# 32 adaLN weight units computed beside queries, keys and values, from a ring of their own

### What does this kernel compute?

```python
(s1, a1, g1, s2, a2, g2) = silu(c) @ w_ada + b_ada          # 9 rows of c; w_ada 1024 x 6144
h  = RMSNorm(x) * (1 + a1) + s1
[q | k | v | hc | B | C | ga | gb] = h @ w_in
att  = stick-breaking attention (prompt, and samples over their cached pages)
conv = B * dwconv3_causal(C * hc)
mix  = (sigmoid(ga) * (att @ w_att_out) + sigmoid(gb) * (conv @ w_conv_out)) @ w_o
x  = x + g1 * mix
x  = x + g2 * (relu((RMSNorm(x) * (1 + a2) + s2) @ w_mlp1)**2 @ w_mlp2)
```

### What was edited?

AdaLN units 16 to 47 leave the ring `raw` and the ticks. They are loaded into two buffers of their own, `ada_raw`, which lie on the first two buffers' worth of the (not yet used) page ring, and are computed after the dense groups of queries and keys (one after each of groups 4 to 23) and of values (12 units over 9 groups). A unit's turn and addition follow the products of the unit after it. The dense groups of that stage rotate over four banks instead of six, as banks 4 and 5 now serve the adaLN units. The first page load waits for all 48 units.

```diff
-        a6 = (0, 1, 2, 3, 4, 5)
+        a4 = (0, 1, 2, 3)
...
-        if k % 3 != 0 and n < 48:
-            ADA_AT[k] = n
-            ADA_TURN_AT[k + 1] = n
-            n += 1
...
+for _n in range(16, 48):
+    ADA_AT.setdefault(_n - 12 if _n < 36 else 24 + (_n - 36) * 9 // 12, []).append(_n)
+ADA_GROUP = {n: g for g in ADA_AT for n in ADA_AT[g]}
...
+def first_load_order():
+    out = []
+    for i in range(2, RAW_OF["dense", 14]):
+        out.append((PLAN.free_at(i - NRAW) if i >= NRAW else -1, 1, i))
+    for n in range(16, 48):
+        out.append((ADA_GROUP[n - 2] if n >= 18 else -1, 0, n))
+    return sorted(out)
...
+        ada_raw = [put(f"ada_raw{s}", [P, 1024], F32, at=ring_at + 4096 * s) for s in (0, 1)]
...
+        ada_ps, turn_ps = bank[5][:, 0:P], bank[4][:, 0:16]
...
+            def load_ada(n):
+                sp.wait_ge(S["ada_done"], n - 1 if n >= 18 else n - 5)
+                sp.dma_start(ada_raw[n % 2][:, :], a["weights"][W_ADA + n]).then_inc(S[f"ada_raw_in{n % 2}"], 16)
...
-                    sp.wait_ge(S["ada_done"], 16)
+                    sp.wait_ge(S["ada_done"], 48)      # first page load
...
-            for i in range(2, RAW_OF["dense", 14]):
-                load_raw(i)
+            for _, which, i in first_load_order():
+                if which:
+                    load_raw(i)
+                else:
+                    load_ada(i)
...
+            def more_ada(g):                            # TensorE
+                for m in ADA_AT[g]:
+                    if m > 16:
+                        pe.wait_ge(S["ada_copied"], ADA_NTH[m - 1] - 7)
+                    ada(m, ada_ps)
+                    if m > 16:
+                        pe.wait_ge(S["mods_done"], ADA_NTH[m - 1])
+                        ada_turn(m - 1, turn_ps)
...
             for g in range(4, QK_N):
                 dense(g, hH, hL)
...
                     head_sums(g - 6)
+                more_ada(g)
...
+            pe.wait_ge(S["mods_done"], 47)
+            ada_turn(47, turn_ps)
...
+            pe.wait_ge(S["mods_done"], 48)
...
-                if k in ADA_TURN_AT:                    # TensorE's ticks
-                    pe.wait_ge(S["beta_done"], min(2 * k + 2, 2 * NSTEP))
-                    ada_turn(ADA_TURN_AT[k], ada_ps)
...
-                if k in ADA_AT:
-                    pe.wait_ge(S["mods_done"], ADA_NTH[ADA_AT[k]])
-                    pe.wait_ge(S["beta_done"], min(2 * k + 2, 2 * NSTEP))
-                    ada(ADA_AT[k], ada_ps)
...
+            def more_ada(g):                            # VectorE
+                for m in ADA_AT.get(g, ()):
+                    ada_copy(m, ada_ps)
+                    if m > 16:
+                        modulation(m - 1, turn_ps[:, 0:9])
```

More of the change, by code:

```diff
@@ L173, in build @@
         self.start("qk")
-        a6 = (0, 1, 2, 3, 4, 5)
+        a4 = (0, 1, 2, 3)
         for u, c in by_blocks((0, 1)):
             if c < 2:
-                self.add("qk", u, c, "d", a6)
+                self.add("qk", u, c, "d", a4)
         for u in (0, 1):
-            self.add("qk", u, 2, "d", a6)
+            self.add("qk", u, 2, "d", a4)
         for u, c in by_blocks(range(2, 8)):
-            self.add("qk", u, c, "d", a6)
+            self.add("qk", u, c, "d", a4)
         self.start("v")
         for t in range(9):
-            self.add("v", (8, 9, 10, 11), t, "a", a6)
+            self.add("v", (8, 9, 10, 11), t, "a", a4)
         self.start("mix")
@@ L287 @@
 MIX0 = PLAN.phase["mix"][0]
-DENSE_A, DENSE_B, ITEM_AT, TURN_AT, ADA_AT, ADA_TURN_AT = {}, {}, {}, {}, {}, {}
+DENSE_A, DENSE_B, ITEM_AT, TURN_AT = {}, {}, {}, {}
 def ticks():
-    g, m, n = MIX0, 0, 16
+    g, m = MIX0, 0
     end = PLAN.phase["merge"][0]
@@ L307, in ticks @@
             TURN_AT[k] = m - 1
-        if k % 3 != 0 and n < 48:
-            ADA_AT[k] = n
-            ADA_TURN_AT[k + 1] = n
-            n += 1
-    assert g == end and m == NITEM and n == 48, (g, end, m, n)
+    assert g == end and m == NITEM, (g, end, m)
     assert sorted(TURN_AT.values()) == list(range(NITEM)), TURN_AT
 ticks()
-SLOTS = ("scores", "dense_a", "sturn", "sscore", "turn", "dense_b", "ada", "sav", "av")
+ADA_AT = {}
+for _n in range(16, 48):
+    ADA_AT.setdefault(_n - 12 if _n < 36 else 24 + (_n - 36) * 9 // 12, []).append(_n)
+ADA_GROUP = {n: g for g in ADA_AT for n in ADA_AT[g]}
+SLOTS = ("scores", "dense_a", "sturn", "sscore", "turn", "dense_b", "sav", "av")
 def place(k, what):
@@ L333, in raw_order @@
 def raw_order():
[L335 to L339, removed]
+    return [("dense", u) for u in range(len(PLAN.where))]
 RAW = raw_order()
@@ L346 @@
 ADA_FIRST = [m for b in range(DB) for m in (b, DB + b)]
-ADA_ORDER = ADA_FIRST + [m for kind, m in RAW if kind == "ada"]
+ADA_ORDER = ADA_FIRST + list(range(16, 48))
 ADA_NTH = {m: i for i, m in enumerate(ADA_ORDER)}
@@ L373, in load_order @@
             kind, n = RAW[i - NRAW]
[L374 to L377, removed]
+            at = PLACE_OF_GROUP[PLAN.free_at(n) - 1] if n >= 14 else -1
             out.append((at, 0, i))
@@ L506, in program @@
         bank = [psum[:, b, :] for b in range(8)]
-        sz_ps, ada_ps, st_ps, o_ps = bank[2][:, 0:P], bank[3][:, 0:P], bank[4][:, 0:P], bank[6][:, 0:P]
+        sz_ps, st_ps, o_ps = bank[2][:, 0:P], bank[4][:, 0:P], bank[6][:, 0:P]
+        ada_ps, turn_ps = bank[5][:, 0:P], bank[4][:, 0:16]
         O_ps, g_ps = bank[7], bank[7][:, 0:64]
@@ L524, in program @@
         S = {n: ctx.enter_context(nc.semaphore(n)) for n in """
-            small_in tables_in x_in0 x_in1 x_in2 x_in3 x_in4 x_in5 x_in6 x_in7 consts raw_in0 raw_in1 raw_in2 split pool_step wv_done
+            small_in tables_in x_in0 x_in1 x_in2 x_in3 x_in4 x_in5 x_in6 x_in7 consts raw_in0 raw_in1 raw_in2 ada_raw_in0 ada_raw_in1 split pool_step wv_done
             ada_in0 ada_in1 ada_in2 ada_in3 ada_in4 ada_in5 ada_in6 ada_in7 ada_in8 ada_in9 ada_in10 ada_in11 ada_in12
@@ L589, in load_raw @@
                     before, m = RAW[i - NRAW]
[L590 to L595, removed]
+                    sp.wait_ge(S["split"], splits_of(m))
+                sp.dma_start(raw[i % NRAW][:, :], a["weights"][PLAN.where[n]]).then_inc(S[f"raw_in{i % NRAW}"], 16)
+            def load_ada(n):
+                sp.wait_ge(S["ada_done"], n - 1 if n >= 18 else n - 5)
+                sp.dma_start(ada_raw[n % 2][:, :], a["weights"][W_ADA + n]).then_inc(S[f"ada_raw_in{n % 2}"], 16)
             def load_kv(i):
@@ L838, in ada @@
                 else:
-                    i = RAW_OF["ada", m]
-                    pe.wait_ge(S[f"raw_in{i % NRAW}"], 16 * (i // NRAW + 1))
-                    src = raw[i % NRAW]
+                    pe.wait_ge(S[f"ada_raw_in{n % 2}"], 16 * ((n - 16) // 2 + 1))
+                    src = ada_raw[n % 2]
                 for kt in range(DB):
@@ L902, in head_sums, with ada_turn @@
                     .then_inc(S["qk_sum"], 1)
+            def ada_turn(m, out):
+                n = ADA_NTH[m]
+                pe.wait_ge(S["ada_copied"], n - 7)
+                pe.matmul(out[:, 0:9], ada_y[n % 2][:, :], sm("sel9"), start=True, stop=True).then_inc(S["ada_turned"], 1)
+            def more_ada(g):
[6 more added lines that the diff above has]
+                        ada_turn(m - 1, turn_ps)
             for g in range(4, QK_N):
@@ L933, in scores @@
                         pe.wait_ge(S["s_beta"], ITEM_AT[k - 1] + 1)
[L934 to L937, removed]
                     at = P * st.i + 512 * st.c
@@ L967, in values @@
                             mm.then_inc(S["av_done"], 1)
[L969 to L972, removed]
             def sample_scores(m, k):
@@ L1583, in _ @@
                     normalise(g - 7)
+                more_ada(g)
             for g in range(QK_N - 3, QK_N):
                 normalise(g)
+                more_ada(g + 7)
+            for g in range(QK_N + 7, QK_N + 9):
+                more_ada(g)
+            modulation(47, turn_ps[:, 0:9])
             dve.wait_ge(S["tables_in"], 32)
@@ L1729, in _ @@
                     evict(DENSE_A[k])
-                if k in ADA_TURN_AT:
-                    modulation(ADA_TURN_AT[k], ada_ps[:, 0:9])
                 if k in TURN_AT:
@@ L1741, in _ @@
                     evict(DENSE_B[k])
-                if k in ADA_AT:
-                    ada_copy(ADA_AT[k], ada_ps)
                 if k in TURN_AT and TURN_AT[k] in (PAGES, NITEM - 1):
```

### What did one profiled run look like?

The page is one execution under the profiler, slowest core; times in us unless marked ns, Lnnn a source line. Parts: engine busy times, 40 slices in busy tenths (PEclk is TensorE's granted clock), DMA queues, the critical chain, the costliest instruction groups (busy, mean ns, idle before and its releaser), DMA issues.

```text
span 1651.4 us, 31754 instructions
## 1 busy us (share of the span) xinstructions
PE 1612.6 (98%) x12312; PEld 1499.9 (91%) x12312; DVE 924.4 (56%) x1627; ACT 463.2 (28%) x816; POOL 605.3 (37%) x426
## 2 busy tenths in 40 slices
PE   7999999999999999999999998999999999999999
PEld 5898788878788878889999998999999999999999
DVE  5554364564544345325542698666666666666666
ACT  6344222222222222223222443222222222222220
POOL 0345043243344334322212115444444444444440
PEclk9999999999999999999999999999999999999999
DMA  9113346656556656634331110111111111111112
GB/s 383 38 48 101 133 165 221 227 205 217 187 175 242 224 203 213 209 131 171 118 131 64 39 39 27 45 46 52 52 52 52 52 52 52 52 52 52 52 39 106
DMA packets 72230, 194.74 MB, mean 118 GB/s; under 512 B 8050, under 2 KB 8563, under 8 KB 72083
## 3 DMA queue, kind: packets, MB, share of 16 engines
q1 hardware_dynamic: 67682, 178.62, 32.0%
q10 hardware_dynamic: 4400, 14.10, 2.3%
HBM read 174.26 MB, written 18.42 MB: 117 GB/s over the span
## 4 chain that ended last, share of the span: by engine, by line
PE 90%; DVE 5%; ACT 2%; issue 2%; POOL 1%; ACTq 0%; DMA 0%; SPq 0%; DVEq 0%; POOLq 0%
PE psum L814 75%; PE psum L939 2%; PE psum L964 2%; PE psum L952 2%; PE psum L988 2%; PE psum L1012 2%; PE psum L844 1%; PE psum L852 1%; DVE h2L L1818 1%; DVE sc L1850 1%; DVE act L1568 1%; POOL wl L715 0%; DVE rsq L1870 0%; PE psum L864 0%; DMA xt<-in_xT 0%
## 5 line engine op out<-in xcount | busy, mean ns | idle before, releaser
L797 POOL TENSOR_TENSOR wl<-raw,wh 128x512 fp32r<-128x512 f32 x148 | 209.2, 1418 | 325.1 <-ACT wh L1416 325.0
L814 PE MATMUL psum<-hH,wh 128*128 128x352 f32 x832 | 277.3, 333 | 1.3 <-POOL wl L715 0.8
L814 PE MATMUL psum<-hL,wh 128*128 128x352 f32 x832 | 268.2, 322 | 0.0
L814 PE MATMUL psum<-hH,wl 128*128 128x352 f32 x832 | 267.7, 322 | 0.0
L814 PE MATMUL psum<-hidH,wh 128*128 128x352 f32 x768 | 248.2, 323 | 4.6 <-DVE act L1937 4.6
L814 PE MATMUL psum<-hidH,wl 128*128 128x352 f32 x768 | 247.9, 323 | 0.0
L814 PE MATMUL psum<-hidL,wh 128*128 128x352 f32 x768 | 247.8, 323 | 0.0
L740 POOL TENSOR_TENSOR beta<-beta,kb 128x512 f32<-128x512 f32 (+3 forms) x96 | 122.6, 1297 | 290.0 <-DVE kb L1620 290.0
L715 POOL TENSOR_TENSOR wl<-raw,wh 128x1024 fp32r<-128x1024 f32 x50 | 121.8, 2436 | 208.5 <-ACT wh L1282 207.9
L814 PEld LDWEIGHTS psum<-hH,wh 128*128 128x128 f32 x832 | 156.7, 188 | 28.4 <-issue 25.5
L1937 DVE SCALAR_TENSOR_TENSOR act<-psum,mods,act 128x352 f32<-128x352 f32 x256 | 145.5, 580 | 50.4 <-PE psum L814 50.4
(11 more groups left out here) (236 smaller groups left out, 3227.7 us busy)
## 6 DMA issues: line engine op xcount, KB each, us to landing
raw<-in_weights SPq DMA_DIRECT2D x152, 512.0 KB, 3.6
ring<-in_cache_k SPq DMA_DIRECT2D x128, 256.0 KB, 3.9
ring<-in_cache_v SPq DMA_DIRECT2D x128, 256.0 KB, 3.6
pre<-in_weights SPq DMA_DIRECT2D x16, 512.0 KB, 16.3
gate_scratch<-gt ACTq DMA_DIRECT2D x14, 528.0 KB, 3.3
act<-gate_scratch SPq DMA_DIRECT2D x14, 528.0 KB, 5.1
xt<-in_xT SPq DMA_DIRECT2D x8, 528.0 KB, 7.3
act<-in_xT SPq DMA_DIRECT2D x8, 528.0 KB, 4.6
```

Source lines behind the costliest of these rows:

```text
L797: pool.tensor_tensor(xl, source_of(i), x.bitcast(F32), ALU.subtract).then_inc(S["split"], 1)
L814: mm = pe.matmul(out, x, y, start=n == 0, stop=n == end)
```

### How fast was the old version?

| what | value |
|---|---|
| time, median of 3 runs | 1652.91 us (1652.69 to 1654.46) |
| the profiled execution: its own time | 1653.27 us |
| its span in the profile | 1651.4 us |
| PE busy in the span | 1612.6 us (98%) |
| DVE, ACT, POOL busy | 924.4, 463.2, 605.3 us |
| PE busy from 0 to 50 us | 38.05 us |
| PE busy from 50 to 100, 100 to 150, 150 to 200 us | 47.31, 49.90, 47.81 us |
| PE matmuls from 100 to 150 us | 291 |
| data moved in the same three stretches | 43, 86, 80 GB/s |
| PE busy from 400 to 500, 500 to 600, 600 to 700 us | 96.45, 98.02, 98.73 us |
| data moved in these | 201, 224, 212 GB/s |
| adaLN products from `raw` | 213.9 to 724.6 us |
| chain that ended last | PE 90%, DVE 5%, ACT 2%, issue 2% |

### Faster or slower?

Slower: a run takes 1.8% more time than it did.

The changed kernel takes 1682.99 us (median of 4 runs, 1680.79 to 1686.19) against 1653.68 us (1652.69 to 1655.73) for the kernel before: a ratio of 1.0178, 95% interval 1.016 to 1.0196. It is slower by 29.3 us.

What follows compares the result with a forecast made beforehand. TensorE was taken to bound both stages. The terms 0 + 2.8 - 1.0 + 1.2 + 1.2 + 0.5 gave +4.7 us on 1652.9; with some waits hidden behind others, the forecast was 1656.5 us, range 1650 to 1664.

Steps and rivals of the forecast that it cites:

- A unit takes 0.60 us of TensorE's stream in either stage: Products 0.46 us plus turn 0.14 us, 32 units: middle stage loses 19 us, queries, keys and values stage gains 19 us.
- TensorE finds the copies done: In the earlier stage, products and turns lag one unit, so no copy waits except three two-unit groups, 1.2 us in all.
- half of the 12 ticks with one group wait 0.46 us more: Middle stage: ticks losing their filler unit make TensorE wait for turned weights, 2.8 us more, at most 5.5 us.
- VectorE's shorter queue in the middle: Middle stage: VectorE has a copy and an addition fewer per unit, which gives back 1 us.
- AdaLN loads are never late: Earlier stage: a unit's load lands in 3.6 us, under a group's 4.1 us; with two buffers it should never be late.
- the dense loads and the late page load cost 0.5 us: Dense loads queued behind adaLN loads, and pages waiting for the last unit, have little slack: 0.5 us.
- The end costs 1.2 us: End of the earlier stage: the last unit is copied, turned and added with nothing beside it, about 1.2 us.
- The way to the other side: Tile switch 0.2 us cheaper beside plain projections: 32 units give back 6.4 us, about 1650 us; faster by over 0.2%: 0.20.

### Why was the prediction wrong?

The main cause of the 29.3 us: between two dense groups an adaLN unit costs TensorE 0.98 us, and on top of that the stage of queries, keys and values took 13.9 us of waits and slow clock, while in the middle stage a unit had cost about 0.4 us net. Leaving all 32 units out of the changed kernel brought it from 1683.0 to 1640.9 us, so they cost 42.0 us there; that kernel without units is only 11.6 us faster than the kernel before, so about that (13.1 us by the length of the middle stage) is all that they had cost in the middle.

Point by point.

- A unit takes 0.60 us of TensorE's stream in either stage, so that the balance of the move is 0: this step failed first. For the middle stage it held: that stage became 15.0 us shorter, and its waits before the values grew by 5.3 us (8.8 to 14.1), so about 20.3 us of TensorE's stream left, 0.63 us a unit (0.62 us if all waits of that stage are counted, 13.1 us before and 17.7 us after). For the new place it did not: a dense group with a unit takes 5.18 us against 4.20 us without. The excess over the forecast is 32 x 0.38 = 12.2 us (all that the stage grew by without waits was 30.8 us, 11.6 us over the 19.2 forecast). The products are not to blame: when they were issued twice, the second set took 0.44 us. The rest lies around them. The forecast took the distance from a unit's products to its neighbour in a place where that neighbour also works on 32-column tiles (580.35 to 580.81, 0.46 us). In the kernel before 21 of the 32 units show this 0.46 us. Where another sort of matmul follows, the same trace has 0.57 us or more, as in the new place (0.57 us, every unit at full clock):

```profile
594.87 0.65 PE L844 MATMUL psum<-raw,cT 128*32 128x128 f32 x16
595.45 0.66 PE L964 MATMUL psum<-AT,vsb 128*64 128x128 f32 x8
```

  The turn was read the same way, as 0.14 us before a transpose; ahead of dense matmuls it is about 0.24 us, and leaving the turns out shortened a group by 0.22 us. The Trainium skill, on its page "TensorEngine Tiling (Array Packing)", section "Key Properties", says that a change of tiling mode drains TensorE. The rows here agree in direction: 0.57 to 0.58 us where the tile form changes behind the products, 0.46 us where it stays. That the drain is the mechanism was argued, not run.
- TensorE finds the copies done, except in the three groups with two units, at 0.4 us each: this failed too, and is the slightly larger miss (13.9 us against 1.2). VectorE had the copy behind two instructions of its queue that wait for ScalarE and that are slow while GpSimd splits weights. With the copy moved ahead of them, and nothing else changed, the kernel took 1667.8 us instead of 1683.0, the stage lost 14.3 us and the clock no longer fell. Against the 1.2 us forecast for these groups the waits were 9.6 us, in five places, and the slow clock that followed cost 4.3 us: of the two groups of values behind the two longest waits, one took 7.4 us from its first matmul to its head sum instead of 5.8, and the other, with its second unit, 2.7 us more than its like. The Trainium skill's page "TensorE: Matmul & The Clock Gate", section "HAM oscillation — how this bites in real kernels", describes matmuls that run slow behind waits, there for a DMA; the trace agrees, with a granted clock of 0.50 from 197.5 to 200 us behind 2.67 us of standstill for VectorE.
- In the middle half of the 12 ticks with one group wait 0.46 us more, 2.8 us, at most 5.5 us: the kind was right, and the size came near the upper bound, 5.3 us. The changed kernel without any units shows nearly the same waits (8.7 and 6.0 us against 8.1 and 6.0), so they come from the emptier middle.
- VectorE's shorter queue in the middle gives back 1 us: nothing of it is to be seen; the waits for VectorE's copy of `AT` grew from 2.4 to 8.1 us.
- AdaLN loads are never late, and the dense loads and the late page load cost 0.5 us: about right, for with all of these in place and the units out, the stage was 1.0 us longer than before. GpSimd did wait 11.9 us for a dense unit's load, behind adaLN loads in SyncE's order, but its split of that unit was done at 160.7 us, and the values start only at 162.2 us.
- The end costs 1.2 us: the two waits seen there are 0.7 us (0.3 and 0.4), where the kernel before waited 0.8 us for the last values.
- The way to the other side, a switch between tile forms that is 0.2 us cheaper beside plain projections, was the opposite of what happened: a unit there was 0.35 us dearer (0.98 against 0.63 us).

The sum as measured, by spans: 30.8 (units' stream in the new place) + 9.6 (waits) + 4.3 (clock) + 0.4 (rest of that stage) - 20.3 (units' stream in the middle) + 5.3 (waits there) + 1.0 (behind) = 31.1 us.

The slow VectorE instructions behind the late copy, kernel after; VectorE's timeline:

```profile
141.94 2.69 DVE L1581 SCALAR_TENSOR_TENSOR act<-act,small,qrs 128x352 f32<-128x352 f32 x1
144.55 0.28 DVE L1538 COPY ada_y<-psum 128x128 f32<-128x128 f32 x1
...
147.26 0.58 DVE L1581 SCALAR_TENSOR_TENSOR act<-act,small,qrs 128x352 f32<-128x352 f32 x1
```

and GpSimd's:

```profile
141.71 2.54 POOL L737 TENSOR_TENSOR wvL<-raw,wvH 128x1024 fp32r<-128x1024 f32 x1
```

The same normalisation takes 0.58 us alone and 2.69 us when it starts inside a GpSimd split; it ends 0.4 us after the split does. TensorE then stood 1.53 us before the products at 144.88 us. In the values' part there is no split beside it: there VectorE was held by ScalarE, whose square waits behind the eviction of the group (VectorE idle 5.9 us before its low square at 170.56 us), and the second unit of the group waited 2.68 us. The Trainium skill's page "SBUF — State Buffer", section "Who interferes with whom", says that a VectorE instruction with two SBUF inputs contends with a GpSimd instruction that reads SBUF; these rows agree, with 2.69 us against 0.58.

### What carries over to other kernels?

Price a small piece of work by its distance between the neighbours that it will have, not by its row among those it has now; and ask whether it fills time in which the engine would wait anyway, since such work is partly free where it stands (here about 0.4 of its 0.63 us were left to pay) and costs its full price elsewhere (0.98 us). When work on one engine needs a hand-over from another, look at what stands ahead of it in that engine's queue: here an order of three calls was worth 15 us of the 29. Where TensorE stands still in a dense stage, allow for a slower clock behind the wait as well: here two waits of 2.7 us were followed by some 4.3 us of it.

### What did the runs show of the hardware?

- A second set of 16 narrow matmul records (8 products) right behind the first costs 0.44 us, but one set between dense groups delays them by 0.77 us (a step of 4.92 us with the turns left out, 4.15 us without units) and a turn of 9 columns by another 0.22 us.
- In the stage of queries, keys and values of the changed kernel TensorE stood still 2.68 and 2.67 us, and the clock was at its lower level for part of the 2.5 us stretches behind both; waits of 1.76, 1.53 and 0.98 us left it at 1.00. Without these waits it stayed at 1.00 from 55 us to the end of the stage.
- The length of the wait alone does not tell whether the clock falls. With the products issued twice, it fell behind one of two waits of 2.24 us; with the turns left out, it fell behind a wait of 1.97 us; in the middle stage of the kernel before, it was 0.50 from 585.0 to 587.5 us, behind a wait of 1.77 us; and in the middle stage of the kernel with the copy moved it stayed at 1.00 behind one of 2.61 us.
- 16 MB of loads more in this stage (154 GB/s from 50 to 150 us, where the kernel before moved 43 and 86), together with two banks fewer, cost TensorE no more than 1.0 us in the kernel with the units left out.
